# A ten-slot weight ring, gate and up kept in PSUM, and router, query and key steps moved in a one-layer mixture-of-experts kernel

### Which function is being tuned?

```python
def moe_ffn(h, ...):                      # h: 256 x 1024
    logits = ht @ w_router + b_router
    top_val, top_idx = lax.top_k(logits, 4)
    combine = sum(one_hot(top_idx, 32) * softmax(top_val))
    for e in range(32):
        gu = ht @ w_gate_up[e] + b_gate_up[e]        # 1024 x 2048 weights
        gate = minimum(gu[:, :1024], 7.0)
        up = clip(gu[:, 1024:], -7.0, 7.0)
        act = (up + 1.0) * (gate * sigmoid(1.702 * gate))
        y = y + combine[:, e:e+1] * (act @ w_down[e] + b_down[e])   # 1024 x 1024

x = x + concat(fox, gated_delta) @ w_out
q = rms_norm((rms_norm(x) @ w_xq).reshape(.., 4, 256)); k = rms_norm(mem_n @ w_xk)
x = x + (softmax(q k^T / 16) @ v) @ w_xo
x = x + moe_ffn(rms_norm(x), ...)
```

### Which lines change?

The ring gets a tenth slot, the first 4096 columns of `work`; it is filled once the last turned probabilities of the cross-attention are in PSUM, and a loop cycle spans five jobs in place of three. To make room, the clamped gate and up stay in their PSUM banks, the sigmoid goes to `aS`, and the product is formed there. In the router, the second token block's rows are permuted before its choice, and the first block's rank and slot marks come before the second's. The queries are projected from raw rows, their root mean square being put into the query norm's epsilon. The last two sums of key squares move behind the second level of the triangular inverse. The last quarter of gate and up of the last job arrives in halves.

```diff
 SLOT = KD * WIDE
-RING = 9
+RING = 10
 OWN = 6
 ...
-        hgT = cut(work, 0, KD, P)
-        actT = cut(work, 1024, KF, P)
-        gS = cut(work, 2048, 2, WIDE)
-        uS = cut(work, 3072, 2, WIDE)
-        sS = cut(work, 4096, 2, WIDE)
-        aS = cut(work, 5120, 2, WIDE)
-        yS = cut(work, 6144, 2, WIDE)
+        hgT = cut(work, 4096, KD, P)
+        actT = cut(work, 5120, KF, P)
+        aS = cut(work, 6144, 2, WIDE)
+        yS = aS
 ...
-        plan_next("kxs0", "kxs1", "X0_0", "X0_1", "kx2", "kx3", "kxs2", "kxs3")
+        plan_next("kxs0", "kxs1", "X0_0", "X0_1", "kx2", "kx3")
+        plan("kxs2", 6)
+        plan("kxs3", 7)
 ...
             if s < OWN:
                 return ring[:, s * SLOT:(s + 1) * SLOT]
-            return (early, kvx, rowsT)[s - OWN][:, :]
+            return (early, kvx, rowsT, work)[s - OWN][:, 0:SLOT]
 ...
-        CYCLE = 3
+        CYCLE = 5
         TURNS = CYCLE * JOB_FILLS // RING
+        LAST_CYCLE, LAST_TURN = divmod(ROUNDS * PAIRS - 1, CYCLE)
 ...
+            def half_quarter(i, p, m, pair, half):
+
+                s = slot_of(p, m)
+                if half == 0:
+                    sp.wait_ge(spent[s], fills_before(i, p, m))
+                sp.dma_start(slot(s).rearrange("p (k n) -> p k n", k=2)[:, half, :],
+                             gu_v[2 * pair + m % 2, 3, :, half, :]).then_inc(landed[s] if half else s_quarter, 16)
+
             def half_fill(i, p, m, pair, half):
 ...
             def job(i, p, pair, last=False):
-                for m in range(JOB_FILLS - 4 if last else JOB_FILLS):
+                for m in range(6 if last else JOB_FILLS):
                     expert_fill(i, p, m, pair)
                 if last:
+                    for half in range(2):
+                        for m in (6, 7):
+                            half_quarter(i, p, m, pair, half)
                     for m in (8, 10):
                         for half in range(2):
                             for a in range(2):
 ...
-            for m, name in ((6, "vx3"), (2, "qx3"), (7, f"xO{XH - 1}"), (0, "xo1"), (1, "xo3"), (8, "lg1")):
+            for m, name in ((6, "vx3"), (2, "qx3"), (9, f"xPT{XH - 1}"), (7, f"xO{XH - 1}"), (0, "xo1"), (1, "xo3"), (8, "lg1")):
                 sp.wait_ge(*full_of(name))
 ...
                 project("kx", kxT, range(i0, i0 + 2), [full_of("gs2"), full_of("gs3"), full_of("kxs0"), full_of("kxs1")], 4)
-                for i in (i0, i0 + 1):
-                    head_roots("kxs", i, XD, max(8, 8 + i - 1), tiles=1)
+                if i0 == 0:
+                    for i in range(2):
+                        head_roots("kxs", i, XD, 8, tiles=1)
 
 ...
                     read(act.activation(Xi[:, tb, :, :], b[:, :].rearrange("p (h c) -> p h c", h=GH), ACT.Copy), f"X{n}_{tb}")
+                if n == 2:
+                    for i in range(2, 4):
+                        head_roots("kxs", i, XD, 7 + i, tiles=1)
             for tb in range(TB):
 ...
-            root_mean_squares(xs, cut(work, 0, TB, D), 0, [[free_of(f"wo{tb}"), free_of(f"wo{2 + tb}")] for tb in range(TB)])
+            for tb in range(TB):
+                act.wait_ge(*free_of(f"wo{tb}"))
+                act.wait_ge(*free_of(f"wo{2 + tb}"))
+                act.activation(cut(work, 0, TB, D)[:, tb, :], xs[:, tb, :], ACT.Square,
+                               accum_out=ss[:, 6 + tb:7 + tb]).then_inc(s_ss, 1)
+                squares[0] += 1
+                act.wait_ge(s_ss, squares[0])
+                act.activation(qeps[:, tb:tb + 1], ss[:, 6 + tb:7 + tb], ACT.Copy, scale=EPS / D, bias=EPS * EPS).then_inc(s_qe, 1)
             memory_values(2)
             project("qx", qxT, range(4), [full_of("kxs2"), full_of("kxs3"), (s_qs, 1), (s_qs, 2)], 8)
             b = bank_of(act, "qs")
-            read(root(xqr[:, :, :], b[:, 0:TB * XH].rearrange("p (t h) -> p t h", t=TB), XD), "qs")
+            act.wait_ge(s_qe, TB)
+            for tb in range(TB):
+                ins = act.activation(xqr[:, tb, :], b[:, XH * tb:XH * tb + XH], ACT.Sqrt, scale=1.0 / XD,
+                                     bias=qeps[:, tb:tb + 1])
+            read(ins, "qs")
 
 ...
                     act.wait_ge(j_g, 2 * j + a + 1)
-                    act.activation(sS[:, a, :], gS[:, a, :], ACT.Sigmoid, scale=ALPHA).then_inc(j_sg, 1)
+                    act.activation(aS[:, a, :], ps[a][:, :], ACT.Sigmoid, scale=ALPHA).then_inc(j_sg, 1)
                 for a in range(2):
 ...
             residual("wo")
-            norm_rows(xs, hn, 0)
             turned("h2T", hT, 2)
 ...
             choose(0)
-            residual("xo", [3])
-            copied(3)
-            row_root(1)
-            choose(1)
-            permuted(1)
-            dve.wait_ge(s_sel, 2)
-
-            for tb in range(TB):
+            sel4 = Sel.rearrange("p t (a s) -> p t a s", a=2)
+            cw4 = CW.rearrange("p t (a s) -> p t a s", a=2)
+
+            def col(buf, j, tb, a):
+                return buf[:, tb, 2 * j + a:2 * j + a + 1] if isinstance(j, int) else buf[:, tb, bass.ds(2 * j + a, 1)]
+
+            def mark_slots(j, tb):
+
+                for a in range(2):
+                    V.tensor_scalar(sel4[:, tb, a, :], slot_no[:, :], col(posx, j, tb, a), None,
+                                    ALU.is_equal).then_inc(j_sel, 1)
+
+            def placed(tb):
+
+                dve.wait_ge(s_sel, tb + 1)
                 b = bank_of(dve, f"rank{tb}")
                 read(V.tensor_tensor(posx[:, tb, 0:NE], b[:, 0:NE], sel[:, tb, :], ALU.mult), f"rank{tb}")
                 dve.wait_ge(*free_of(f"rank{tb}"))
 
+            residual("xo", [3])
+            placed(0)
+            mark_slots(0, 0)
+            copied(3)
+            row_root(1)
+            permuted(1)
+            choose(1)
+            placed(1)
 ...
-
-                for tb in range(TB):
-                    for a in range(2):
-                        V.tensor_scalar(sel4[:, tb, a, :], slot_no[:, :], col(posx, tb, a), None,
-                                        ALU.is_equal).then_inc(j_sel, 1)
+                for tb in (1,) if first else range(TB):
+                    mark_slots(j, tb)
                 if first:
 ...
-                    V.tensor_scalar(gS[:, a, :], ps[a][:, :], LIMIT, None, ALU.min).then_inc(j_g, 1)
-                    V.tensor_scalar(uS[:, a, :], ps[2 + a][:, :], LIMIT, -LIMIT, ALU.min, ALU.max).then_inc(j_u, 1)
+                    g, u = ps[a][:, :], ps[2 + a][:, :]
+                    V.tensor_scalar(g, g, LIMIT, None, ALU.min).then_inc(j_g, 1)
+                    V.tensor_scalar(u, u, LIMIT, -LIMIT, ALU.min, ALU.max).then_inc(j_u, 1)
+                    dve.wait_ge(j_sg, 2 * j + a + 1)
+                    dve.wait_ge(j_g, 2 * j + a + 1)
+                    V.tensor_tensor(aS[:, a, :], aS[:, a, :], g, ALU.mult).then_inc(j_t, 1)
                     dve.wait_ge(j_u, 2 * j + a + 1)
-                    dve.wait_ge(j_g, 2 * j + a + 1)
-                    V.scalar_tensor_tensor(uS[:, a, :], uS[:, a, :], 1.0, gS[:, a, :], ALU.add, ALU.mult).then_inc(j_t, 1)
-                    dve.wait_ge(j_sg, 2 * j + a + 1)
                     dve.wait_ge(j_t, 2 * j + a + 1)
-                    V.tensor_tensor(aS[:, a, :], uS[:, a, :], sS[:, a, :], ALU.mult).then_inc(j_a, 1)
+                    V.scalar_tensor_tensor(aS[:, a, :], u, 1.0, aS[:, a, :], ALU.add, ALU.mult).then_inc(j_a, 1)
 ...
-            for i in range(2, 4):
-                evacuated(f"kx{i}")
-                sumsq("kxs", ones, i, 1)
-
 ...
+                if n == 2:
+                    for i in range(2, 4):
+                        evacuated(f"kx{i}")
+                        sumsq("kxs", ones, i, 1)
 ...
-            turn_rows(hn, "h2T", 5)
+            for i in range(4):
+                evacuated(f"wo{i // 2}")
+                evacuated(f"wo{2 + i // 2}")
+                b = into(pe, f"h2T{i}")
+                rows = xs[:, i // 2, :].rearrange("p (d k) -> p k d", k=KD)
+                for k in range(4):
+                    ins = M.transpose(b[:, P * k:P * k + P], rows[:, 4 * (i % 2) + k, :], ident[:, :])
+                filled(ins, f"h2T{i}")
 ...
             logit_parts(1, 0)
-            keep_warm(3)
+            keep_warm(1)
+            pe.wait_ge(s_sel, 1)
+            b = into(pe, "rank0")
+            filled(M.matmul(b[:, 0:NE], prefix[:, :], sel[:, 0, :], start=True, stop=True), "rank0")
             turn_raw(3)
             keep_warm(1)
             logit_parts(1, 1)
             logits(1)
 
-            pe.wait_ge(s_sel, 1)
-            b = into(pe, "rank0")
-            filled(M.matmul(b[:, 0:NE], prefix[:, :], sel[:, 0, :], start=True, stop=True), "rank0")
             keep_warm(1)
 ...
-                    pe.wait_ge(j_g, 2 * j)
-                    pe.wait_ge(j_u, 2 * j)
+                    pe.wait_ge(j_a, 2 * j)
 ...
-                    w = tiles(i, p, (2 * q, 2 * q + 1), 2)
-
```

(58 more changed lines are left out.)

### What did one profiled run look like?

How to read it: one execution, slowest core, us unless ns; L and a number is a source line. 1 busy time by engine, 2 the same in 40 slices (tenths; PEclk the granted TensorE clock), 3 DMA queues, 4 the chain that set the end, 5 groups by cost and what they waited for, 6 DMA issues and landing times.

```text
span 1285.1 us, 14014 instructions
## 1 busy us (share of the span) xinstructions
PE 1215.1 (95%) x5742; PEld 588.5 (46%) x5742; DVE 346.5 (27%) x673; ACT 157.6 (12%) x295; POOL 41.7 (3%) x73
## 2 busy tenths in 40 slices
PE   8999999999999999998989999998989999999898
PEld 7687887468444343343423334342433333343323
DVE  2747653412132213120221303120212203031202
ACT  3353321013111000010100000000100000000001
POOL 4100220000000000000000000000000000000000
PEclk9999999999999999999999999999999999999999
DMA  8634410282779999999999999999999999999996
GB/s 251 233 120 132 141 67 1 87 317 88 305 291 428 428 428 428 428 426 430 427 430 428 428 428 429 428 428 429 429 428 429 427 429 427 429 427 427 428 422 274
DMA packets 56645, 445.39 MB, mean 347 GB/s; under 512 B 12472, under 2 KB 12504, under 8 KB 31384
## 3 DMA queue, kind: packets, MB, share of 16 engines
q1 hardware_dynamic: 53560, 444.69, 83.6%
q10 hardware_dynamic: 3040, 0.08, 0.1%
HBM read 443.69 MB, written 1.07 MB: 346 GB/s over the span
## 4 chain that ended last, share of the span: by engine, by line
PE 65%; DMA 32%; issue 1%; DVE 1%; ACT 1%; POOL 0%; SPq 0%; POOLq 0%; DVEq 0%; ACTq 0%
DMA ring<-in_w_down_dram 19%; PE ps L2007 18%; PE ps L1960 14%; DMA early<-in_w_down_dram 10%; PE ps L1408 8%; PE ps L1905 4%; PE ps L1415 4%; DMA kvx<-in_w_gate_up_dram 2%; PE ps L1641 2%; PE ps L1714 2%; PE ps L1855 1%; PE ps L1496 1%; PE ps L1976 1%; PE ps L1912 1%; PE ps L1606 1%
## 5 line engine op out<-in xcount | busy, mean ns | idle before, releaser
L1960 PE MATMUL ps<-ring,work 128*64 128x512 f32 x1376 | 350.2, 608 | 28.0 <-DMA ring<-in_w_gate_up_dram 17.4
L1960 PEld LDWEIGHTS ps<-ring,work 128*64 128x64 f32 x1376 | 111.7, 140 | 233.2 <-issue 222.9
L2007 PE MATMUL ps<-ring,work 128*64 128x512 f32 x688 | 194.4, 596 | 6.4 <-DMA early<-in_w_down_dram 3.2
L1326 DVE TENSOR_TENSOR xs<-xs,ps 128x512 f32<-128x512 f32 x64 | 44.1, 688 | 403.2 <-PE ps L1912 403.2
L1960 PE MATMUL ps<-early,work 128*64 128x512 f32 x256 | 116.2, 608 | 3.0 <-DMA kvx<-in_w_gate_up_dram 3.0
L1960 PE MATMUL ps<-kvx,work 128*64 128x512 f32 x256 | 113.2, 595 | 0.0
L2007 PEld LDWEIGHTS ps<-ring,work 128*64 128x64 f32 x688 | 57.5, 137 | 94.9 <-issue 79.0
L881 ACT ACTIVATE work<-work 128x512 f32<-128x512 f32 x32 | 20.2, 630 | 573.1 <-DVE work L1338 573.1
L1408 PE MATMUL ps<-rowsT,ring 128*128 128x256 f32 x384 | 84.4, 380 | 3.1 <-DVE rowsT L950 3.1
L1960 PE MATMUL ps<-rowsT,work 128*64 128x512 f32 x160 | 73.9, 617 | 10.3 <-DMA ring<-in_w_gate_up_dram 10.3
L2007 PE MATMUL ps<-rowsT,work 128*64 128x512 f32 x176 | 79.2, 597 | 2.9 <-DMA ring<-in_w_down_dram 2.8
(11 more groups left out here) (305 smaller groups left out, 1109.3 us busy)
## 6 DMA issues: line engine op xcount, KB each, us to landing
ring<-in_w_gate_up_dram SPq DMA_DIRECT2D x86, 2048.0 KB, 31.1
ring<-in_w_down_dram SPq DMA_DIRECT2D x40, 2048.0 KB, 31.8
early<-in_w_gate_up_dram SPq DMA_DIRECT2D x16, 2048.0 KB, 33.2
kvx<-in_w_gate_up_dram SPq DMA_DIRECT2D x16, 2048.0 KB, 30.0
rowsT<-in_w_down_dram SPq DMA_DIRECT2D x10, 2048.0 KB, 31.1
rowsT<-in_w_gate_up_dram SPq DMA_DIRECT2D x10, 2048.0 KB, 31.0
ring<-in_w_in_dram SPq DMA_DIRECT2D x7, 2048.0 KB, 10.0
early<-in_w_down_dram SPq DMA_DIRECT2D x5, 2048.0 KB, 31.8
```

Source lines behind the costliest of these rows:

```text
L1326: V.tensor_tensor(dst, dst, ps[banks[tb]][:, :], ALU.add).then_inc(j_add, 1)
L1960: ins = M.matmul(ps[b][r, :], hgT[:, k, r], w[a][:, kk, WIDE * b:WIDE * b + WIDE], start=False, stop=(k == KD - 1))
L2007: ins = M.matmul(ps[4 + b][r, :], actT[:, k, r], w[a][:, kk, WIDE * b:WIDE * b + WIDE], start=False, stop=(k == KF - 1))
```

### How fast was the old version?

| what | value |
|---|---|
| median of 3 runs | 1287.09 us |
| profiled execution, its own time | 1286.87 us |
| its span in the trace | 1285.1 us |
| TensorE matmul busy | 1215.1 us (95%) |
| VectorE / ScalarE / GpSimd busy | 346.5 / 157.6 / 41.7 us |
| moved by DMA | 445.39 MB, mean 347 GB/s |
| TensorE clock granted | 0.991 of full speed |

### What was predicted before the run?

The prediction took full DMA queues at some 428 GB/s to bound the kernel from about 372 us. Savings of 4.9 + 2.8 + 1.5 = 9.2 us from 1287.1 gave 1277.9, predicted as 1278 us, range 1273 to 1282.5.

### Did it help?

Run time stayed within half a per cent, down by 0.29%.

The kernel takes 1284.07 us (median of 9 runs, 1283.41 to 1284.8), the kernel before 1287.78 us beside it. The ratio is 0.9971, with a 95% interval of 0.9963 to 0.9979: faster, by 3.7 us. That lies outside the range that was given, on its slow side. The profiled execution took 1283.76 us. Its span is 1282.0 us, where the kernel before has 1285.1 us: 3.1 us less.

A forecast was written before the change was run, and what follows sets the result against it.

The forecast's parts named there:

- the tenth slot: Weight ring: one 2 MB tile fetched between 323 and 354 us, in queue gaps, saves 4.9 us at 428 GB/s.
- freeing the first slot sooner: Before the expert stage: first slot free sooner than 371.74 us, through moved key sums and router steps, saving 2.8 us.
- the tail: Last job's gate and up: halves put 3.5 of 7.09 us ahead of the last landing; 1.5 us counted.
- the longer loop body: Expert loop of five jobs: no term in the sum; appears only in the slower outcome of about 1293 us.
- the time at which the queues become full plus the bytes still to come: Expert stage: with a tail added, sets the end; queues run without a gap from about 372 us at some 428 GB/s.
- a wait of TensorE at sums of key squares: Triangular inverse: moving the last key sums takes away a 1.84 us TensorE wait, counted as 1.8 us.
- 1.0 us in the router: Router chain: second block's permutation (0.74 us) leaves it, with about 0.3 us of first-block marks.
- the 0.3 us for marks: Router: first-block marks leave the chain, about 0.3 us of the router's 1.0 us.
- The raw rows of the queries: Query projection: counted as zero, since TensorE had other matmuls up to its transposes there.
- rival outcome: Expert jobs: slots free late, queues idle 1 us in each of 15 jobs, about 1293 us; slower given 0.03.

### Why the prediction missed

It said faster and the kernel is faster, but by 3.7 us where 9.2 us were summed (4.9 for the tenth slot, 2.8 for freeing the first slot sooner, 1.5 in the tail), and the 1284.1 us lie above the range of 1273 to 1282.5 us. The traces add up as follows: 5.1 us gained by the slot, 2.0 us by the earlier freeing, 3.4 us lost with the longer loop body and 0.6 us lost in the tail, which gives the 3.1 us between the two spans.

**The main cause: the loop body of five jobs.** The prediction took the end for the time at which the queues become full plus the bytes still to come at 428 GB/s plus a tail, and put the longer loop body at nothing in that sum. This is the step that failed. A weight tile comes over 16 DMA engines, and TensorE waits for the one that lands last. Ten slots with twelve tiles a job repeat after 60 tiles, so the body has to span five jobs (nine slots: 36 tiles, three jobs), and its code is fetched over the same engines: 19 packets of 16 KB between 600 and 1100 us, none with the body of three. Between tile 53 and tile 178 of the 192 the last engine took 616.5 us in place of 613.1 us, while the first took 611.6 us against 611.7 us. That is a loss of 3.4 us, the largest part of the 5.5 us that are missing (6.1 us by the spans). With a ring of nine in both, the jobs written out fifteen times over fetched 16 packets there and took 616.4 us where the body of three took 613.3 us, and the kernel was 6.9 us slower (1293.08 and 1286.16 us).

That the packets are the cause is also seen in time. Summed over the 16 engines, the lag behind the first one grew from 17.7 us at tile 53 to 58.9 us at tile 178 with the body of five. With the body of three it stood at 17.4 us at tile 53 and at 18.6 us at 1020 us, without a packet, and reached 24.2 us only with the three packets behind the loop. That is some 2 us of lag a packet, more than its own 1.0 to 1.1 us; why stays open.

The average rate shows a part of this, if it is read finely. The mean of the 16 landings took 614.2 us between the two tiles in place of 612.2 us, and the weights moved between 600 and 1100 us fell from 214.28 to 213.46 MB, 0.4%, which at 428 GB/s is 1.9 us. The other 1.4 us of the 3.4 are in the spread alone. In rates of whole GB/s, 427 to 429, this is hardly seen.

The count of instructions fits. In TensorE's groups of the page after, a job has 128 matmul rows of gate and up, 64 of down, 32 of gather and 8 of scatter, and with biases and turns some 254, each with a weight load: about 510 instructions a job, 1,500 for three and 2,500 for five. The Trainium skill, page "Runtime: NRT & Kernel Launch", section "Instruction fetch mechanics", says that TensorE's instruction memory holds 2048 instructions and is refilled in 16 KiB blocks of 256 over a DMA queue of the sequencer's own. By that size the body of three fits and that of five does not, and the traces agree: 16,384 bytes a packet, none while the body of three repeats, and ten from 722 to 976 us in the second pass over the body of five, which is 10 x 256 = 2,560 instructions. The same section calls the cost of crossing a block "mostly hidden". From TensorE it nearly is here: between 600 and 1100 us its one wait that nothing in the profile explains is 2.01 us, behind the branch back in the loop of five. It is not hidden from an engine of the DMA that has no idle time, as the packet's 1.0 to 1.1 us and the steps of 0.5 to 0.9 us in the spread show.

**The tenth slot's own worth was right.** 4.9 us were predicted. The first DMA engine lands tile 178 at 1193.97 us in place of 1201.04 us, 7.1 us sooner, of which 2.0 us are the earlier freeing of the first slot: 5.1 us are left. Of this, 1.5 us or so reach the end. Without the slot, and with the body of three, the kernel was 2.2 us faster than the kernel before; with both it is 3.7 us faster, so slot and loop together gave about 1.5 us, by ratios whose intervals overlap. Filling the slot once only and keeping the body of three took 1283.13 us (ratio 0.9961 against 0.9971, intervals that overlap too): in the loop the last engine kept its time, 611.9 us, but the nine slots ran short before (409 GB/s between 400 and 425 us), and the last engine was already 2.7 us behind that of the full change at tile 53.

**Freeing the first slot sooner: 2.0 us, 2.8 predicted.** The prediction added 1.8 us for a wait of TensorE at sums of key squares and 1.0 us in the router. The slot comes free at 369.74 us in place of 371.74 us. Two of the other kernels, with the same steps ahead of it, freed it at 369.51 and 369.73 us. The third, the one with nine slots and three jobs, freed it at 370.99 us, and its granted clock averaged 0.99 between 256 and 372 us where the others had 1.00: 3.4 us of it were at the lower level, 1.2 GHz. The wait of 1.84 us at the key sums went, but the sums are still done two levels later: the transposes of the query rows start at 269.22 us in place of 270.44 us, 1.2 us sooner. The router gives the other 0.8 us, where 1.0 was said; the 0.3 us for marks in that sum stood in no row beside it, but the marks ahead of the gather take 0.42 us now in place of 0.74 us. The raw rows of the queries brought nothing, as predicted: from those transposes to the first query matmul it is 3.4 us both before (270.44 to 273.79 us) and after (269.22 to 272.65 us).

**The tail: 1.5 us predicted, 0.6 us lost.** From the landing of tile 178 to the end of the span it is 81.04 us in place of 80.46 us. That stretch is mostly TensorE's own work. The prediction took the 7.09 us of gate and up behind their last landing for time that halves of the last quarter could bring forward. This step failed too: work can move ahead only into a wait, and TensorE had waited only 0.61 us there. TensorE's timeline before:

```profile
1226.57 1.14 PE L1855 MATMUL ps<-masks,pairsel 32*128 32x512 f32 x8 [3.06 <-issue]
...
1254.51 0.61 PE L1960 MATMUL ps<-early,work 128*64 128x512 f32 x1 [0.61 <-DMA kvx<-in_w_gate_up_dram]
```

and after:

```profile
1222.64 2.09 PE L1898 MATMUL ps<-masks,pairsel 32*128 32x512 f32 x8 [2.80 <-issue]
...
1257.98 0.74 PE L2019 MATMUL ps<-ident,work 128*128 128x128 f32 x4 [0.18 <-DVE work L1380]
1259.70 0.64 PE L2054 MATMUL ps<-rowsT,work 128*64 128x512 f32 x1 [0.76 <-ACT work L912]
...
1271.54 3.65 PE L2054 MATMUL ps<-ring,work 128*64 128x512 f32 x16 [0.49 <-DMA ring<-in_w_down_dram]
```

The 0.61 us wait is gone, and waits of 0.18 and 0.76 us for the activation and of 0.49 us for the last down half stand in its place. The first two, within 0.01 us, are in all four traces of kernels that carry the change and not in the one before. Two causes are possible: with the halved order the first gate and up banks are done nearer the end of the matmuls, or the activation in PSUM takes longer, as TensorE waits for it twice, 0.9 us together, between 600 and 1200 us of the full change too and never before. No run took back either alone, so this stays open; a difference of 0.6 us between two single executions is small beside the 1.4 us over which the nine times of one kernel vary.

The prediction also named a rival outcome: the activation in place and the five-job body stretch the jobs until slots come free late and the queues idle, which would end at about 1293 us. It had the right suspect, the five-job body, and the wrong road. The queues were as full as before (a share of 100.4% and 100.7% between 600 and 1100 us); single DMA engines fell behind.

### What carries over to other kernels?

When a kernel is bound by weights that stream through a ring, what counts is when the last of the DMA engines lands its share: compare first and last landings of the same tile, and do not stop at the average rate. Ring length and tiles per job set the length of the loop body, so look at the code packets of the DMA view in a stretch where the loop turns; if they appear with a longer body, charge them to the slowest engine. And before a last transfer is split, see how long the engine really waited for it, since the work behind a landing is no wait.

### What did the runs show that was not expected?

- The loop of three jobs (about 1,500 TensorE instructions) turned for 500 us without one code packet. The loop of five (about 2,500) was fetched again in its second pass, ten packets from 722 to 976 us, 1.0 to 1.1 us each.
- Delays of single DMA engines add up and were not made good while the queues stayed full: in the full change the spread of a tile's landings grew from 2.14 us at tile 53 to 7.03 us at tile 178 and 8.46 us at the last tile, against 4.40 us before.
- At the branch into the last job TensorE stood still for 2.7 to 3.2 us in every kernel, with no releaser in the profile, and within some microseconds the granted clock was at its lower level for a while. The windows of the full change show 0.72 of full speed in the second stretch, which is part of the time at the lower level, 1.2 GHz:

```profile
1216.00:1222.00 6.00, 3.84 (x18) 1.00 (x14) 0.00 (x0) 1.19 (x2) 0.00 (x0) 1.00 0.99 416
1222.00:1228.00 6.00, 5.36 (x22) 1.73 (x24) 0.00 (x0) 0.00 (x0) 0.00 (x0) 0.72 1.01 425
```

The Trainium skill, page "Runtime: NRT & Kernel Launch", section "Instruction fetch mechanics", says that a taken branch out of the current window of two such blocks has to wait until the code at its target is fetched. The wait of 2.80 us at the branch fits that, and so does one of 2.01 us behind the branch back in the loop of five; no run here removed a branch. The loop of three does not fit a window of two blocks: its body is longer than 512 instructions, and its branches back at 748 and 924 us had neither such a wait nor a code packet. Here the measurement decides.
